# The low part of the turned weights moves ahead of the scan in VectorE's slot

## The chip, the core and the metric

The kernel runs on one core of one Trainium2 chip. A core has five engines with their own instruction queues: TensorE (PE in the profile, with its weight loads as PEld), VectorE (DVE), ScalarE (ACT), GpSimd (POOL) and SyncE (SP, which issues the DMAs). Each engine takes its instructions strictly in the order of its program; engines wait for each other by semaphores. The metric is the time of one execution on the device in microseconds.

## What is computed

One inference step of a small streaming encoder layer: 2048 prompt frames and 32 further frames, model width 1024. After an RMS norm and one input projection, half of the mixing width goes through stick-breaking attention (8 heads of 64), the other half through a chunked sliding-window attention; both are gated, joined, projected and added to the input. The part that matters here is the stick-breaking attention over the prompt:

```python
def stick_breaking(q, k, v, q_pos, k_pos):
    z = jnp.einsum('bqhd,bkhd->bhqk', q, k).astype(jnp.float32) * (HEAD_DIM ** -0.5)
    mask = k_pos[None, :] < q_pos[:, None]
    log_keep = jnp.where(mask, jax.nn.log_sigmoid(-z), 0.0)
    after = lax.cumsum(log_keep, axis=3, reverse=True) - log_keep
    w = jnp.where(mask, jnp.exp(jax.nn.log_sigmoid(z) + after), 0.0)
    return jnp.einsum('bhqk,bkhd->bqhd', w.astype(v.dtype), v)
```

Put without logarithms: the weight of a key is sigmoid(z) times the product of sigmoid(-z) over all later keys that the query may see. The kernel calls sigmoid(z) "take", sigmoid(-z) "keep", and the running product "kept".

## The kernel before

The program has stages one after the other: the norm, the two projection stages, the decode of the 32 further frames, and last the stick-breaking stage (`stick_breaking_stage`), which holds the change. That last stage runs two streams side by side on all engines. One is the attention. The other is the "flow": the gate projection and the output projection of the same rows, cut into matmul atoms that fill TensorE between the attention's instructions.

The attention is cut into units. A unit is one head, one block of 512 queries and one block of 512 keys. The queries are taken in four blocks, q = 0 to 3. In block q each head has q + 1 units: first the diagonal one (key block equal to query block, masked, so its tiles are 128, 256, 384 and 512 wide), then q full ones. A unit has four slots, numbered c over the whole stage, n = c mod 4 in the unit. The number of slots is 32 in phase 0 (q = 0), 64 in phase 1, 96 in phase 2 and 128 in phase 3, 320 in all. Some slots follow in which only the flow ends.

For slot c each score tile goes through these steps, written here with the line by which the profile names them:

- front(c), TensorE: the scores of 128 queries against the keys, into one of two PSUM tiles `c_score` (L1489, L1490; L1492 adds the mask).
- sigmoids(c), ScalarE: keep and take from the scores (L1343 into `f_keep`, L1346 into `cache_k_rows`).
- scan(c), VectorE: the running product of keep along the keys (L1424, `f_kept`). Its second tensor operand is a column of the score tile, so it also holds that tile.
- weigh(c), GpSimd: weight = take times kept (L1318, `c_weight`).
- turn(c), TensorE: transposes of the weights of a whole unit for 128 keys, into one of two PSUM tiles `c_turn` (L1501).
- back_hi(c), ScalarE: the high part of the turned weights, PSUM to SBUF (L1354, `c_w_hi`); back_lo(c), VectorE: the low part, turned weights minus the high part (L1432, `c_w_lo`).
- mix(c), TensorE: values times high part plus values times low part, summed in `c_o` (L1514, L1515). After the last unit of a head, `finish` on ScalarE (L1359) and then on VectorE (L1437) takes the sum out of `c_o`.

The order on every engine is written by hand as one loop over c, with the steps at fixed distances. In slot c TensorE does turn(c), front(c+8), the flow atoms (L1534 to L1536) and mix(c-3). ScalarE does finish, back_hi(c), sigmoids(c+8), then the flow's work: the high part of new weights (L1092), copies or sigmoids of the flow's sums (L1371, L1380) and of the gated rows (L1391). GpSimd does weigh(c+5) and two helpers. VectorE does scan(c+7), finish, back_lo(c), then the flow's work: the low part of gated rows (L1458, `XL` or `f_lo`), and what takes finished sums out of PSUM (L1443, L1451).

The waits that matter below are these. front(c) may start when sigmoids(c-2) and scan(c-2) are done, since it overwrites their score tile; so front(c+9), which stands behind turn(c+1) in TensorE's slot c+1, waits for scan(c+7). scan(c) waits for both sigmoids(c). back_hi(c) waits for turn(c), back_lo(c) for back_hi(c). turn(c) waits for back_lo(c-2). mix(c) waits for back_lo(c), and at the first slot of a head also for VectorE's finish of the head before.

```python
            def front(c):
                u, j = UNITS[c // QB], c % QB
                after(pe, take_ready, c - 1)
                after(pe, scanned, c - 1)
...
            def back_lo(c):
                u, n = UNITS[c // QB], c % QB
                dve.wait_ge(hi_ready, c + 1)
```

Of the kernel before, what the change touches and what calls it, by code (L numbers as in the profile page):

```python
# [36 lines left out]
def f32(ap):  # L37

    return ap.bitcast(F32)
# [430 lines left out]
def after(eng, signal, count):  # L470

    if count > 0:
        eng.wait_ge(signal, count)
# [474 lines left out]
SB_SLOTS = PHASE_START[NSB]  # L948
# [165 lines left out]
def stick_breaking_stage(nc, s, flow):  # L1114
# [13 lines left out]
    with ExitStack() as ctx:  # L1128
# [47 lines left out]
        def m_cols(b):  # L1176
            return SB + NS if b == 0 else SB
# [10 lines left out]
        def m_steps(c, lag):  # L1188

            return [n for n, slot in M_STEPS.items() if slot + lag == c]  # L1190
# [3 lines left out]
        def ended(c, lag=0):  # L1194

            return [p for p in pieces if p.end() + lag == c]
# [9 lines left out]
        def mix_home(b):  # L1206

            return 1 if b == NSB - 1 else 0
# [204 lines left out]
        @block.vector  # L1413
        def _(dve):
            def scan(c):
                u, j = UNITS[c // QB], c % QB
                dve.wait_ge(keep_ready, c + 1)
                dve.wait_ge(take_ready, c + 1)
                after(dve, weighted, c - 3)
                after(dve, scanned, c - 3)  # L1420
                n = u.width(j) + (0 if u.diagonal else 1)
                down = slice(n - 1, None, -1)
                above = 1.0 if u.diagonal else kept[:, j, 0:1]
                dve.tensor_tensor_scan(kept[:, j, down], keep[:, c % 2, down],  # L1424
                                       score[c % 2][:, 0:1].to_broadcast([P, n]), above,
                                       ALU.mult, ALU.bypass).then_inc(scanned, 1)
# [4 lines that stand above are left out]
                cols = slice(P * n if u.diagonal else 0, SB)  # L1431
                dve.tensor_tensor(w_lo[n][:, cols], turn_ps[c % 2][:, cols], f32(w_hi[n][:, cols]),  # L1432
                                  ALU.subtract).then_inc(lo_ready, 1)

            def finish(u):
                dve.wait_ge(o_lo_out, u.head + 1)
                dve.tensor_tensor(o_sum[u.e][0:HD, :], o_ps[0:HD, :], o_sum[u.e][HD:P, :],  # L1437
                                  ALU.add).then_inc(o_ready, 1)

            def silu(p):  # L1440
                n = gate_number[p.number]
                dve.wait_ge(sig_ready, n + 1)
                dve.tensor_tensor(part[n % 2][:, 0:p.cols], flow_ps[p.bank][:, 0:p.cols], part[n % 2][:, 0:p.cols],  # L1443
                                  ALU.mult).then_inc(flow_free[p.bank], 1)

            def residual(p):
                n = rows_number[p.number]
                dve.wait_ge(flow_ready, p.number + 1)
                dve.wait_ge(res_in[n % RES], 16 * (n // RES + 1))
                r = slice(0, P if p.kind == ROWS else NS)  # L1450
                dve.tensor_tensor(res[n % RES][r].rearrange("p j c -> p (j c)"), flow_ps[p.bank][r, :],  # L1451
                                  res[n % RES][r].rearrange("p j c -> p (j c)"), ALU.add).then_inc(flow_free[p.bank], 1)

            def mixed_lo(n):
                b, j = divmod(n, DT)
                dve.wait_ge(m_hi_ready, n + 1)
                hi, lo = (a[mix_home(b)][:, MIX_ORDER[j], 0:m_cols(b)] for a in (flow.hi, flow.lo))
                dve.tensor_tensor(lo, o_in[n % 2][:, 0:m_cols(b)], f32(hi), ALU.subtract).then_inc(m_lo_ready, 1)  # L1458

            dve.wait_ge(flow.cleared, 1)  # L1460
            for c in range(SLOT_0, SLOTS_ALL):
                number, n = divmod(c, QB)
                if 0 <= c + 7 < SB_SLOTS:
                    scan(c + 7)
                if n == 3 and 1 <= number <= len(UNITS) and UNITS[number - 1].last:
                    finish(UNITS[number - 1])
                if 0 <= c < SB_SLOTS:
                    back_lo(c)
                for m in m_steps(c, M_LO):
                    mixed_lo(m)  # L1470
                for p in ended(c, 1):
                    if p.kind == GATE:
                        silu(p)
                    elif p.kind in (ROWS, SROWS):
                        residual(p)
# [436 lines left out]
```

## Time and profile before

| | |
|---|---|
| median of 3 runs | 1629.51 us (1629.09 to 1634.06) |
| the profiled execution: its time, its span | 1632.45 us, 1630.6 us |
| busy over the span: PE, PEld | 1458.9 us (89%), 1217.1 us (75%) |
| busy over the span: DVE, ACT, POOL | 1034.8 us (63%), 905.9 us (56%), 598.1 us (37%) |
| stick-breaking stage, slots 0 to 319 | about 810 us to 1568 us of the span |

The span is the time from the first to the last instruction of the profiled execution. An engine's busy time counts the time in which it has an instruction of its own running; waits, branches and DMA issues are not in it. Matmul records overlap, since the engine takes the next matmul while the last one drains, so the start of a record says more than its end. A wait shown in brackets behind a row is the engine's idle time before that row, with the instruction that ended it, so far as the profile can tell.

### The profile page before, as it was taken

The page shows a single profiled execution, that of the slowest core. Times are in us where ns is not written, and L with a number is a line of the kernel's source. Part 1 is how long each engine was busy: PE and PEld are TensorE (multiplying, and loading weights), DVE is VectorE, ACT ScalarE, POOL GpSimd, SP SyncE. Part 2 cuts the span into 40 slices and gives each one's busy share as a digit, 9 for nine tenths or more (in the row PEclk, how much of TensorE's full clock was granted, in tenths as well). Part 3 has the DMA queues.
Part 4 walks back from the last instruction along what each step waited for, and adds up shares of the span by engine and source line. Part 5 has one row for each costly group of instructions (what it writes and reads, how often), then busy time and mean ns, then how long its engine had stood idle before and what let it go on. Part 6 is the DMA issues. An engine that isn't in the chain of part 4 may idle for free. (4 is left out here: it accounts for less than half of the span.)

```text
span 1630.6 us, 23640 instructions
## 1 busy us (share of the span) xinstructions
PE 1458.9 (89%) x7794; PEld 1217.1 (75%) x7794; DVE 1034.8 (63%) x1446; ACT 905.9 (56%) x1922; POOL 598.1 (37%) x497
## 2 busy tenths in 40 slices
PE   3698997999998898896799899989999998999989
PEld 2576785777777777775799789967888777877767
DVE  5355541656655655753467776678878799888841
ACT  7322222454543544452477666667777787777731
POOL 1010012120110120110455864557565677565742
PEclk9798897999898999997799999999999999999999
DMA  5034424443343342334587867666475555434533
GB/s 209 27 142 150 153 66 153 129 127 111 107 126 114 108 142 85 118 124 137 141 267 223 232 196 225 185 189 193 151 216 173 171 177 177 120 117 143 180 120 104
DMA packets 257981, 245.79 MB, mean 151 GB/s; under 512 B 21472, under 2 KB 190296, under 8 KB 257096
## 3 DMA queue, kind: packets, MB, share of 16 engines
q1 hardware_dynamic: 257864, 244.32, 49.4%
q8 instruction: 62, 1.02, 0.3%
q14 instruction: 55, 0.45, 0.1%
HBM read 163.74 MB, written 80.71 MB: 150 GB/s over the span
## 5 line engine op out<-in xcount | busy, mean ns | idle before, releaser
L1318 POOL TENSOR_TENSOR c_weight<-cache_k_rows,f_kept 128x512 f32<-128x512 f32 (+2 forms) x320 | 306.4, 984 | 91.7 <-PE c_turn L1501 79.3
L1424 DVE TENSOR_TENSOR_SCAN f_kept<-f_keep,f_kept,c_score 128x513 f32<-128x513 f32 x192 | 245.2, 1277 | 44.3 <-ACT cache_k_rows L1346 37.2
L1432 DVE TENSOR_TENSOR c_w_lo<-c_turn,c_w_hi 128x512 fp32r<-128x512 f32 (+1 forms) x320 | 191.9, 600 | 79.7 <-ACT c_w_hi L1354 76.8
L1354 ACT ACTIVATE c_w_hi<-c_turn 128x512 fp32r<-128x512 f32 (+1 forms) x320 | 171.4, 536 | 127.8 <-PE c_turn L1501 124.4
L1096 POOL TENSOR_TENSOR f_w_lo<-f_w_raw,f_w_hi 128x1024 fp32r<-128x1024 f32 x64 | 154.0, 2407 | 200.6 <-ACT f_w_hi L1092 200.5
L871 PE MATMUL b_ps<-XH,w_w_hi 128*128 128x512 f32 (+1 forms) x480 | 191.0, 398 | 6.6 <-DVE b_vwin L822 6.6
L1346 ACT ACTIVATE cache_k_rows<-c_score 128x512 f32<-128x512 f32 (+2 forms) x320 | 173.1, 541 | 31.7 <-POOL c_weight L1318 31.5
L873 PE MATMUL b_ps<-XH,w_w_lo 128*128 128x512 f32 (+1 forms) x480 | 184.0, 384 | 0.0
L872 PE MATMUL b_ps<-XL,w_w_hi 128*128 128x512 f32 (+1 forms) x480 | 183.9, 383 | 0.0
L1501 PE MATMUL c_turn<-ident,c_weight 128*128 128x128 f32 x1088 | 172.4, 274 | 4.9 <-POOL c_weight L1318 3.0
L1343 ACT ACTIVATE f_keep<-c_score 128x512 f32<-128x512 f32 (+2 forms) x320 | 171.1, 535 | 10.0 <-PE c_score L1492 5.2
L1501 PEld LDWEIGHTS c_turn<-ident,c_weight 128*128 128x128 f32 x1088 | 133.8, 141 | 37.1 <-POOL c_weight L1318 6.4
L248 POOL TENSOR_TENSOR w_w_lo<-w_w_raw,w_w_hi 128x1024 fp32r<-128x1024 f32 x18 | 44.5, 2470 | 317.9 <-ACT w_w_hi L243 317.9
L1489 PE MATMUL c_score<-f_k,f_q 128*128 128x512 f32 (+2 forms) x320 | 142.3, 445 | 15.5 <-DVE f_kept L1424 7.0
L1514 PE MATMUL c_o<-c_w_hi,f_v 128*128 128x512 f32 (+1 forms) x320 | 118.3, 370 | 16.0 <-issue 15.4
L1534 PE MATMUL c_flow<-XH,f_w_hi 128*128 128x272 f32 (+1 forms) x384 | 129.7, 338 | 0.0
L1424 DVE TENSOR_TENSOR_SCAN f_kept<-f_keep,c_score 128x128 f32<-128x128 f32 (+3 forms) x128 | 104.4, 817 | 35.3 <-ACT cache_k_rows L1346 30.5
L409 DVE RECIPROCAL a_inv<-a_root 128x512 f32<-128x512 f32 (+1 forms) x25 | 68.8, 2753 | 89.9 <-ACT a_root L359 89.8
L1535 PE MATMUL c_flow<-XL,f_w_hi 128*128 128x272 f32 (+1 forms) x384 | 124.8, 325 | 0.0
L1536 PE MATMUL c_flow<-XH,f_w_lo 128*128 128x272 f32 (+1 forms) x384 | 124.7, 325 | 0.0
L1490 PE MATMUL c_score<-f_k,f_q 128*128 128x512 f32 (+2 forms) x320 | 117.7, 368 | 0.0
L1515 PE MATMUL c_o<-c_w_lo,f_v 128*128 128x512 f32 (+1 forms) x320 | 117.4, 367 | 0.0
(227 smaller groups left out, 3251.6 us busy)
## 6 DMA issues: line engine op xcount, KB each, us to landing
f_k<-k_parts SPq DMA_DIRECT2D x80, 256.0 KB, 4.1
f_v<-v_parts SPq DMA_DIRECT2D x80, 256.0 KB, 2.7
f_q<-q_parts SPq DMA_DIRECT2D x64, 256.0 KB, 5.1
f_w_raw<-in_w_in SPq DMA_DIRECT2D x32, 512.0 KB, 4.1
f_w_raw<-in_w_out SPq DMA_DIRECT2D x32, 512.0 KB, 4.4
w_w_raw<-in_w_in SPq DMA_DIRECT2D x18, 512.0 KB, 5.3
x_rows<-in_x_prompt SPq DMA_DIRECT2D x4, 2048.0 KB, 10.1
b_qraw<-normT SPq DMA_DIRECT2D x32, 256.0 KB, 3.9
```

The lines of the kernel that those rows point to most:

```text
L871: pe.matmul(out, w.hi[c % 2][:, dt, :], xh, start=(dt == 0), stop=False)
L872: pe.matmul(out, w.hi[c % 2][:, dt, :], xl, start=False, stop=False)
L873: last = pe.matmul(out, w.lo[c % 2][:, dt, :], xh, start=False, stop=(dt == DT - 1))
L1096: pool.tensor_tensor(self.w_lo[j % 3][:], self.w_raw[j % 2][:], f32(self.w_hi[j % 3][:]), ALU.subtract).then_inc(self.w_lo_ready, 1)
L1318: pool.tensor_tensor(weight[:, u.number % 2, j, 0:n], take[:, j, 0:n], kept[:, j, 1:n + 1], ALU.mult).then_inc(weighted, 1)
L1343: act.activation(keep[:, c % 2, 0:n], score[c % 2][:, 0:n], ACT.Sigmoid, scale=-SCALE)\
L1346: act.activation(take[:, j, 0:n], score[c % 2][:, 0:n], ACT.Sigmoid, scale=SCALE)\
L1354: act.activation(w_hi[n][:, cols], turn_ps[c % 2][:, cols], ACT.Copy).then_inc(hi_ready, 1)
L1424: dve.tensor_tensor_scan(kept[:, j, down], keep[:, c % 2, down], score[c % 2][:, 0:1].to_broadcast([P, n]), above, ALU.mult, ALU.bypass).t ...
L1432: dve.tensor_tensor(w_lo[n][:, cols], turn_ps[c % 2][:, cols], f32(w_hi[n][:, cols]), ALU.subtract).then_inc(lo_ready, 1)
L1489: pe.matmul(out, flow.q[u.e][:, 0, P * j:P * j + P], keys, start=True, stop=False)
L1501: last = pe.transpose(turn_ps[c % 2][:, j * P:(j + 1) * P], weight[:, u.number % 2, j, n * P:(n + 1) * P], s.ident[:])
```

## The change

In VectorE's loop the scan of slot c+7 moves from the head of the slot to behind the finish and the low part of slot c. No instruction is added, none is taken away, no wait is written or removed, and the loops of the other four engines are the same.

```diff
             for c in range(SLOT_0, SLOTS_ALL):
                 number, n = divmod(c, QB)
-                if 0 <= c + 7 < SB_SLOTS:
-                    scan(c + 7)
                 if n == 3 and 1 <= number <= len(UNITS) and UNITS[number - 1].last:
                     finish(UNITS[number - 1])
                 if 0 <= c < SB_SLOTS:
                     back_lo(c)
+                if 0 <= c + 7 < SB_SLOTS:
+                    scan(c + 7)
                 for m in m_steps(c, M_LO):
                     mixed_lo(m)
```

The first place is on VectorE in phase 3, from the end of a head (slot 259) into the first full-width slots of the next (slots 260 to 262). The scan is printed here as SCALAR_TENSOR_TENSOR with `f_kept` as output. Before, in VectorE's program:

```order
1134 L1424 SCALAR_TENSOR_TENSOR f_kept<-f_keep,f_kept,c_score 128x513
1135 L1437 TENSOR_TENSOR c_o_sum<-c_o,c_o_sum 64x512
1136 L1432 TENSOR_TENSOR c_w_lo<-c_turn,c_w_hi 128x128
1137 L1424 SCALAR_TENSOR_TENSOR f_kept<-f_keep,f_kept,c_score 128x513
1138 L1432 TENSOR_TENSOR c_w_lo<-c_turn,c_w_hi 128x512
1139 L1424 SCALAR_TENSOR_TENSOR f_kept<-f_keep,f_kept,c_score 128x513
1140 L1432 TENSOR_TENSOR c_w_lo<-c_turn,c_w_hi 128x512
```

With the change, the same stretch of VectorE's program, from the finish (L1437) on:

```order
1134 L1437 TENSOR_TENSOR c_o_sum<-c_o,c_o_sum 64x512
1135 L1432 TENSOR_TENSOR c_w_lo<-c_turn,c_w_hi 128x128
1136 L1424 SCALAR_TENSOR_TENSOR f_kept<-f_keep,f_kept,c_score 128x513
1137 L1432 TENSOR_TENSOR c_w_lo<-c_turn,c_w_hi 128x512
1138 L1424 SCALAR_TENSOR_TENSOR f_kept<-f_keep,f_kept,c_score 128x513
1139 L1432 TENSOR_TENSOR c_w_lo<-c_turn,c_w_hi 128x512
1140 L1424 SCALAR_TENSOR_TENSOR f_kept<-f_keep,f_kept,c_score 128x513
```

The rows alternate as before, but each pair has turned round: the scan (266, 267, 268) that stood ahead of the finish or of the low part of its slot (259, 260, 261) now stands behind it.

The second place is on TensorE at slots 260 and 261, the engine that waits for the scan; its program is the same before and after. L1501 opens a slot (turn), L1489 and L1490 are front, L1534 to L1536 a flow atom, L1514 and L1515 mix:

```order
5487 L1501 MATMUL c_turn<-ident,c_weight 128x128 x4
5488 L1489 MATMUL c_score<-f_k,f_q 128x512
5489 L1490 MATMUL c_score<-f_k,f_q 128x512
5490 L1534 MATMUL c_flow<-XH,f_w_hi 128x512
5491 L1535 MATMUL c_flow<-XL,f_w_hi 128x512
5492 L1536 MATMUL c_flow<-XH,f_w_lo 128x512
5493 L1514 MATMUL c_o<-c_w_hi,f_v 128x384
5494 L1515 MATMUL c_o<-c_w_lo,f_v 128x384
5495 L1501 MATMUL c_turn<-ident,c_weight 128x128 x4
5496 L1489 MATMUL c_score<-f_k,f_q 128x512
```

Nothing moved here. Row 5496 is the first matmul of front(269), which needs scan(267); row 5487 is turn(260), which back_hi(260) and back_lo(260) need.

## Rows read from the trace of the kernel before

**Rows 1.** The page's second part: TensorE's busy tenths and granted clock in 40 slices.
```profile
PE   3698997999998898896799899989999998999989
PEclk9798897999898999997799999999999999999999
```

**Rows 2.** Windows of phases 0 to 3: length, busy PE, PEld, DVE, ACT, POOL, clock.
```profile
810.00:882.00 72.00, 71.34 (x539) 68.43 (x539) 52.15 (x85) 52.36 (x124) 41.32 (x42) 1.00 0.86 252
882.00:1061.00 179.00, 174.23 (x1117) 155.67 (x1115) 126.87 (x161) 121.09 (x256) 108.55 (x89) 1.00 0.74 210
1061.00:1291.00 230.00, 218.58 (x1173) 180.24 (x1171) 181.40 (x226) 169.97 (x336) 140.70 (x120) 0.99 0.60 180
1291.00:1568.00 277.00, 259.69 (x1403) 211.24 (x1401) 240.11 (x288) 214.51 (x423) 181.39 (x154) 1.00 0.50 152
```

**Rows 3.** The windows of back_hi alone (L1354): one for each slot.
```profile
1291.00:1568.00 277.00, 71.37 (x128) 1.00 0.50 152
```

**Rows 4.** The timeline of slots 260 and 261: start, duration, engine, line.
```profile
1441.10 1.27 DVE L1424 TENSOR_TENSOR_SCAN f_kept<-f_keep,f_kept,c_score 128x513 f32<-128x513 f32 x1
...
1441.50 0.60 PE L1501 MATMUL c_turn<-ident,c_weight 128*128 128x128 f32 x4
...
1442.14 0.60 ACT L1354 ACTIVATE c_w_hi<-c_turn 128x512 fp32r<-128x512 f32 x1 [0.92 <-PE c_turn L1501]
...
1442.77 0.69 DVE L1432 TENSOR_TENSOR c_w_lo<-c_turn,c_w_hi 128x512 fp32r<-128x512 f32 x1 [0.39 <-ACT c_w_hi L1354]
...
1443.45 0.60 PE L1501 MATMUL c_turn<-ident,c_weight 128*128 128x128 f32 x4
...
1443.80 1.28 DVE L1424 TENSOR_TENSOR_SCAN f_kept<-f_keep,f_kept,c_score 128x513 f32<-128x513 f32 x1 [0.34 <-ACT cache_k_rows L1346]
1443.80 0.48 PE L1489 MATMUL c_score<-f_k,f_q 128*128 128x512 f32 x1
```

**Rows 5.** VectorE's next row in the same timeline.
```profile
1445.00 0.67 DVE L1432 TENSOR_TENSOR c_w_lo<-c_turn,c_w_hi 128x512 fp32r<-128x512 f32 x1
```

**Rows 6.** The timeline at a place where front stood waiting for a scan.
```profile
1343.07 1.27 DVE L1424 TENSOR_TENSOR_SCAN f_kept<-f_keep,f_kept,c_score 128x513 f32<-128x513 f32 x1
...
1344.44 0.30 PE L1489 MATMUL c_score<-f_k,f_q 128*128 128x128 f32 x1
```

**Rows 7.** TensorE's waits, 810 to 1568 us: total, times, longest.
```profile
PE c_o L1514 <- issue: 15.4, 17, 2.0
PE c_score L1489 <- DVE f_kept L1424: 7.0, 11, 1.9
...
PE c_turn L1501 <- DVE c_w_lo L1432: 1.7, 2, 1.6
```

**Rows 8.** The timeline around the finish of slot 259, VectorE.
```profile
1438.87 1.28 DVE L1424 TENSOR_TENSOR_SCAN f_kept<-f_keep,f_kept,c_score 128x513 f32<-128x513 f32 x1 [0.27 <-issue]
1440.18 0.68 DVE L1437 TENSOR_TENSOR c_o_sum<-c_o,c_o_sum 64x512 f32<-64x512 f32 x1
```

**Rows 9.** The same stretch, ScalarE's finish.
```profile
1438.86 0.60 ACT L1359 ACTIVATE c_o_sum<-c_o 64x512 f32<-64x512 f32 x1
```

**Rows 10.** The same stretch, TensorE's first mix of the new head.
```profile
1440.97 0.47 PE L1514 MATMUL c_o<-c_w_hi,f_v 128*128 128x512 f32 x1 [0.87 <-issue]
```

**Rows 11.** Groups by form on ScalarE, 810 to 1568 us: the flow's weights.
```profile
L1092 ACT ACTIVATE f_w_hi<-f_w_raw 128x1024 fp32r<-128x1024 f32 x54 | 57.8, 1071 | 0.0
```

**Rows 12.** Groups by form on VectorE, 810 to 1568 us.
```profile
L1424 DVE TENSOR_TENSOR_SCAN f_kept<-f_keep,f_kept,c_score 128x513 f32<-128x513 f32 x192 | 245.2, 1277 | 44.3 <-ACT cache_k_rows L1346 37.2 <-issue 5.3 <-POOL c_weight L1318 0.7
...
L1458 DVE TENSOR_TENSOR XL<-c_o_in,XH 128x512 fp32r<-128x512 f32 x16 | 17.8, 1115 | 0.0
```

**Rows 13.** The window of the projection and decode stages, columns as in the windows above.
```profile
490.00:780.00 290.00, 245.27 (x1239) 201.08 (x1238) 163.97 (x311) 125.80 (x313) 37.12 (x25) 0.90 0.41 121
```

**Rows 14.** TensorE's timeline at 471 us, with the clock at its low level.
```profile
471.37 0.63 PE L871 MATMUL b_ps<-XH,w_w_hi 128*128 128x512 f32 x1
471.80 0.63 PE L872 MATMUL b_ps<-XL,w_w_hi 128*128 128x512 f32 x1
```

## The prediction

> **What bounds the kernel now.** I read the page's slices first. From the 21st on, where the stick-breaking stage runs, TensorE is busy eight or nine tenths and its clock stands at nine tenths or more in nearly every slice [rows 1]. The windows of the four phases then give each engine's share: in phase 3 TensorE is busy 259.69 of 277 us, VectorE 240.11, ScalarE 214.51, GpSimd 181.39, at a clock of 1.00, the 2.4 GHz level [rows 2]. So TensorE sets the pace and idles little, with VectorE close behind. Phase 3 has 128 slots [rows 3]; by the slot counts of the code a slot takes 2.25 us in phase 0 (72/32), 2.80 in phase 1 (179/64), 2.40 in phase 2 (230/96) and 2.16 in phase 3 (277/128).
>
> The timeline of slot 260 shows the order in time that the change upsets [rows 4]. turn(260) ends at 1442.10 (1441.50 + 0.60). VectorE has been scanning slot 267 since 1441.10, ahead of that turn, and is done at 1442.37. back_hi(260) runs on ScalarE from 1442.14 to 1442.74, back_lo(260) on VectorE from 1442.77 to 1443.46. TensorE begins front(269) at 1443.80, behind turn(261). front(269) needs scan(267), which was done 1.43 us earlier: that is the slack of the scan today, and it is why TensorE waited for a scan only 11 times, 7.0 us in all, in the whole stage [rows 7].
>
> **What the change removes, adds and moves.** Nothing is added or removed; each scan goes behind one low part, so VectorE's busy time stays. What counts is a wait that gets a new position. back_lo(c) waits for back_hi(c), which waits for turn(c). Queued behind this wait there now stands scan(c+7), whose own inputs are long ready, and front(c+9) waits for it on TensorE, with a flow atom, mix and the next turn queued behind front. So a chain is made: turn(c), back_hi(c), back_lo(c), scan(c+7), front(c+9). VectorE never runs ahead of TensorE's current slot any more.
>
> Its length from the end of turn(c) for full-width tiles, from the rows of slot 260: 0.04 to back_hi, 0.60 for it, 0.03 to back_lo, 0.69 for it [rows 4]; then the scan, 1.28 [rows 12], which may start 0.08 before the record of the low part ends, as the low part at 1445.00 did behind a scan ending at 1445.08 [rows 4, 5]; then 0.10 from the end of a scan to the front that waits for it (1343.07 + 1.27 = 1344.34, front at 1344.44) [rows 6]. Sum: 0.04 + 0.60 + 0.03 + 0.69 - 0.08 + 1.28 + 0.10 = 2.66 us.
>
> TensorE wants to begin front(c+9) earlier: one slot after turn(c) ended, less the 0.25 us by which front's record starts before the end of the turn's (1444.05 - 1443.80) [rows 4]. That is 2.00 us in phase 0, 2.55 in phase 1, 2.15 in phase 2, 1.91 in phase 3. Late by 2.66 less these: 0.11, 0.51 and 0.75 us in phases 1, 2 and 3. (In slot 260 itself: 2.66 against 1.70, 0.96 late.) In phase 0 all slots are diagonal and their tiles mostly narrower; only the first slot of each unit has the full length, about 0.6 late, 8 times, 5 us.
>
> A stall is not paid in each slot. If front(c+9) is late, turn(c+2) is late by as much, so slot c+2 hands its chain on late too; but slot c+1's chain started before, with turn(c+1) on time, and its scan comes while TensorE still works off the delay. Two slots thus take one chain (2.66) plus TensorE's work from front(c+9) to the end of turn(c+2), and the delay is paid once in two slots. In phase 3: 64 x 0.75 = 48 us; in phase 2: 48 x 0.51 = 24.5; in phase 1: 32 x 0.11 = 3.5; phase 0: 5. Together 81 us.
>
> Against this stands a gain. TensorE's largest wait in the stage is ahead of the first mix of a head, 17 times, 15.4 us, which the profile puts to "issue" [rows 7]. The timeline shows what it is: ScalarE's finish ended at 1439.46 [rows 9], but VectorE was in a scan until 1440.15 and began its finish at 1440.18 [rows 8]; the mix followed at 1440.97 after 0.87 us of idle time [rows 10]. With the finish ahead of the scan some 0.7 us of that goes, in all 11 us of the 15.4. About half of such idle time lies in the stretch that the new chain covers anyway, so I take 6 us off.
>
> Two corrections I can only bound. Downwards: the diagonal slots of phases 1 to 3 have narrower tiles, so their chain is shorter. If none of them were late, only the full-width slots would count: 48 x 0.75 + 32 x 0.51 + 16 x 0.11 = 54 us. Upwards: what stands ahead of back_hi on ScalarE or of back_lo on VectorE now lies in the chain, where today the scan's slack hides it. The weights' high parts are 54 of 1.07 us [rows 11]. In a stalled slot of some 2.55 us ScalarE has 2.55 - 3 x 0.60 = 0.75 left, so each is 0.3 too long, 17 us, half of them on the path: 8. The gated rows' low parts on VectorE take 1.12 us [rows 12]; with 32 of them and 2.55 - 1.97 = 0.58 free, 17 us, half: 8. And slots are uneven: slot 260 is 0.21 later than phase 3's mean, and where a slot is long nothing is paid back. I let unevenness and queues (some +16 and more) and narrow tiles (-27 at most) cancel, and keep 81 - 6 = 75 us.
>
> A rule of the Trainium skill would make less of it. In this row TensorE's busy time is 94% of phase 3 but the weight loads' 211.24 us only 76% [rows 2]. The page "Perfetto Trace Analysis", section "Identifying the Most-Contended Engine", holds matmul busy time a bad measure of TensorE's headroom and would judge it, besides the FLOP rate, by the busy share of the weight loads. By the loads TensorE would have (277 - 211.24)/128 = 0.51 us free in each slot of phase 3, and only 0.24 of the 0.75 would hurt. By the rows above I don't take that: the engine is in order, and the front that is late begins right behind the turn today.
>
> **The profiled execution** took 1632.45 us, 2.9 above the median of 1629.51. 1632.45 + 75 = 1707.5, on the median's footing 1704.6; I say 1706.
>
> **The rivals.**
> *Queues in full* (upwards): each weight and gated row ahead of the chain counts whole (34 us rather than 16), and all slots are late like slot 260 (64 x 0.96 + 48 x 0.72 = 96 for phases 3 and 2, for 72.5): 81 + 24 + 34 = 139 at most, about 1768. For it: VectorE is 87% busy in phase 3, with little room. Against it: a slower pace gives every other engine more time.
> *Only the full-width slots, and the whole finish gain*: 54 - 15 = 39, 1668. For it: the diagonal slots hold today's longest idle stretches, which absorb a late scan.
> *TensorE has room behind its busy figure*: 64 x 0.24 = 15 us in phase 3, in phase 2 (230 - 180.24)/96 = 0.52 covers the 0.51; less the finish gain, about 1635 to 1645. Against it: the 0.25 of overlap between turn and front is all that the records show.
> *The clock falls.* In the stage before, TensorE is busy 245.27 of 290 us (85%) and its clock is 0.90, a fifth of the time at 1.2 GHz [rows 13]; there, matmuls of 512 columns start 0.43 apart [rows 14]. Stalled, phase 3 would be busy about 80%. A fifth of 850 us at a pace of some 3.8 us a slot (2.03 of TensorE's work nearly doubled) rather than 2.55 costs 170 x 0.33 = 56 us more: about 1762. Against it: the idle pieces are each under 1 us here, and phase 3 kept 1.00 with 17 us idle. The skill's page "TensorE: Matmul & The Clock Gate", section "A second HAM failure mode: psum-queue depth-cycling", reports a kernel whose frequent short idles between groups of matmuls did make the clock swing; no run here shows that so far.
> *Faster*: one mechanism, the finish. If the scan still comes in time, the earlier finish alone acts and takes 11 to 15 us: about 1617. It decides if a slot, less 0.25, is longer than 2.66 us, so from 2.9 us a slot; phase 1 with 2.80 comes near, phases 2 and 3 are far from it. That low parts come earlier gains nothing: turn waited for one twice, 1.7 us [rows 7].
> *No change*: gain and stall cancel, 1630.
>
> **How the numbers follow.** The forecast, 1690 to 1735, has 0.50; queues in full (1735 to 1770) 0.18; only full-width slots (1655 to 1690) 0.18; TensorE's room 0.04; the clock 0.04; faster 0.04; no change 0.02. Within 0.3%, about 5 us, a measurement of this kernel cannot tell a change from none. Slower by more: 0.94; within: 0.02; faster: 0.04. The range takes the two neighbours and the clock: 1665 to 1766.
>
> **What would show it.** Right: in full-width slots of phase 3 the scan starts behind the low part of its slot, about 1.3 us after the turn ended, and ends near 2.6; front starts 0.1 behind the scan; idle time before L1489 put to the scan rises from 7 us to some 70 or 80, nearly all in phases 2 and 3; VectorE waits for the high part in most slots, and its waits for sigmoids (37.2 us before the full-width scan [rows 12]) vanish; the idle ahead of the first mix of a head shrinks; pitch of phase 3 near 2.55 us, phase 1 almost as before; clock still 1.00. Wrong: front starts before its scan's expected end, or the idle time lies before turn or mix, or the clock in phases 2 and 3 drops.

## The result and the profile after

The changed kernel takes 1707.13 us (median of 4 runs, 1703.48 to 1712.92) against 1630.72 for the kernel before (median of 4 runs). The ratio is 1.0469, 95% interval 1.0435 to 1.0504: slower by 76.4 us. The prediction was 1706 with a range of 1665 to 1766.

The page after, its first and second part; the rows that answer to [rows 1] are the last two:

```profile
span 1704.9 us, 23640 instructions
...
PE 1492.7 (88%) x7794; PEld 1223.3 (72%) x7794; DVE 1020.0 (60%) x1446; ACT 922.3 (54%) x1922; POOL 601.2 (35%) x497
...
PE   4699997989989988977999999899999888888879
PEclk9898998999989999988999999999999999999999
```

The number of instructions is the same, and the clock stays at nine tenths or more through the whole stage. The windows of phases 0 to 3 after, columns as in [rows 2]; each begins and ends at the first turn of a phase to within 1 us:

```profile
808.00:886.00 78.00, 74.15 (x541) 68.91 (x540) 49.35 (x84) 53.24 (x124) 41.54 (x41) 1.00 0.84 234
886.00:1075.00 189.00, 181.31 (x1113) 158.68 (x1112) 119.98 (x161) 123.58 (x257) 108.52 (x88) 0.98 0.69 198
1075.00:1329.00 254.00, 228.44 (x1170) 181.38 (x1169) 178.28 (x226) 174.14 (x336) 141.48 (x121) 0.99 0.55 163
1329.00:1643.00 314.00, 276.44 (x1405) 214.53 (x1404) 238.21 (x289) 223.13 (x423) 183.33 (x154) 1.00 0.46 135
```

Against 72, 179, 230 and 277 us the phases grew by 6, 10, 24 and 37 us, together 77: the whole loss lies in this stage. VectorE's busy time is the same or less (238.21 for 240.11 in phase 3), so the engine whose order changed does no more work than before.

TensorE's waits in the stage after (total, times, longest), to be read against [rows 7]:

```profile
PE c_score L1489 <- DVE f_kept L1424: 58.2, 101, 3.4
PE c_score L1489 <- issue: 7.6, 20, 1.1
...
PE c_o L1514 <- issue: 2.5, 6, 0.6
```

VectorE's waits in the same stretch, first after and then the same two rows before (810 to 1568 us):

```profile
DVE c_w_lo L1432 <- ACT c_w_hi L1354: 216.1, 236, 4.6
DVE c_o_sum L1437 <- ACT c_o_sum L1359: 31.7, 30, 2.5
```

```profile
DVE c_w_lo L1432 <- ACT c_w_hi L1354: 76.8, 114, 4.0
...
DVE c_o_sum L1437 <- ACT c_o_sum L1359: 9.3, 14, 1.6
```

front's wait for the scan rose from 7.0 us to 58.2, and the wait ahead of a head's first mix fell from 15.4 to 2.5. VectorE's waits are now all for ScalarE: for its high parts, and for its part of the finish. The same slot 260 as in [rows 4], timeline of the kernel after:

```profile
1500.07 0.60 PE L1501 MATMUL c_turn<-ident,c_weight 128*128 128x128 f32 x4
...
1500.70 0.60 ACT L1354 ACTIVATE c_w_hi<-c_turn 128x512 fp32r<-128x512 f32 x1
...
1501.33 0.69 DVE L1432 TENSOR_TENSOR c_w_lo<-c_turn,c_w_hi 128x512 fp32r<-128x512 f32 x1 [0.70 <-ACT c_w_hi L1354]
...
1501.94 1.27 DVE L1424 TENSOR_TENSOR_SCAN f_kept<-f_keep,f_kept,c_score 128x513 f32<-128x513 f32 x1
...
1502.32 0.60 PE L1501 MATMUL c_turn<-ident,c_weight 128*128 128x128 f32 x4
...
1503.36 0.47 PE L1489 MATMUL c_score<-f_k,f_q 128*128 128x512 f32 x1 [0.44 <-DVE f_kept L1424]
...
1504.83 0.60 PE L1501 MATMUL c_turn<-ident,c_weight 128*128 128x128 f32 x4
```

The chain stands here row by row: turn(260) ends at 1500.67, high part, low part, scan(267) to 1503.21, front(269) at 1503.36, which is 2.69 us behind the turn (the prediction's chain: 2.66). Without the stall front would have begun 0.25 us before turn(261) ended, at 1502.67; it came 0.69 later. The bracket shows only 0.44 of that, since the record of the turn still counts as busy while it drains. With a quarter of a microsecond hidden so in each of the 121 waits of front above, that makes some 30 us (an estimate). It is most of what TensorE's busy time in the four phases rose by with the same matmuls, from 723.8 us to 760.3, and it is why the idle time in the waits is less than the loss.

### The profile page after: what moved, and what is told of

Its sections match the earlier page's. It is cut to its first block, busy times and chain, and to the rows that moved or that the text cites. A ratio compares the mean times of both kernels' runs of the same rounds, so it can differ in the third digit from the quotient of the medians.

```text
span 1704.9 us, 23640 instructions
## 1 busy us (share of the span) xinstructions
PE 1492.7 (88%) x7794; PEld 1223.3 (72%) x7794; DVE 1020.0 (60%) x1446; ACT 922.3 (54%) x1922; POOL 601.2 (35%) x497
## 4 chain that ended last, share of the span: by engine, by line
PE 31%; DVE 8%; issue 7%; ACT 4%; POOL 3%; DMA 1%; DVEq 0%; SPq 0%; POOLq 0%; ACTq 0%
DVE f_kept L1424 7%; PE c_flow L1534 5%; PE c_flow L1535 5%; PE c_flow L1536 5%; PE c_score L1489 4%; PE c_turn L1501 4%; PE c_score L1490 2%; ACT c_w_hi L1354 2%; PE c_o L1514 2%; PE c_o L1515 2%; POOL c_weight L1318 2%; POOL c_o_in L1325 1%; POOL f_w_lo L1096 1%; PE c_flow L1549 1%; DVE c_w_lo L1432 1%
## 5 line engine op out<-in xcount | busy, mean ns | idle before, releaser
L1354 ACT ACTIVATE c_w_hi<-c_turn 128x512 fp32r<-128x512 f32 (+1 forms) x320 | 171.0, 535 | 151.9 <-PE c_turn L1501 149.7
L1489 PE MATMUL c_score<-f_k,f_q 128*128 128x512 f32 (+2 forms) x320 | 140.9, 440 | 72.7 <-DVE f_kept L1424 58.2
L1501 PE MATMUL c_turn<-ident,c_weight 128*128 128x128 f32 x1088 | 171.9, 273 | 0.1
L1501 PEld LDWEIGHTS c_turn<-ident,c_weight 128*128 128x128 f32 x1088 | 134.6, 141 | 29.8 <-DVE c_w_lo L1432 1.0
L248 POOL TENSOR_TENSOR w_w_lo<-w_w_raw,w_w_hi 128x1024 fp32r<-128x1024 f32 x18 | 44.5, 2471 | 315.6 <-ACT w_w_hi L243 315.6
L1489 PEld LDWEIGHTS c_score<-f_k,f_q 128*128 128x128 f32 x320 | 60.5, 189 | 113.6 <-issue 84.0
L1534 PE MATMUL c_flow<-XH,f_w_hi 128*128 128x272 f32 (+1 forms) x384 | 130.2, 339 | 0.0
L1536 PE MATMUL c_flow<-XH,f_w_lo 128*128 128x272 f32 (+1 forms) x384 | 125.3, 326 | 0.0
L1514 PE MATMUL c_o<-c_w_hi,f_v 128*128 128x512 f32 (+1 forms) x320 | 117.8, 368 | 3.1 <-issue 2.5
L1490 PE MATMUL c_score<-f_k,f_q 128*128 128x512 f32 (+2 forms) x320 | 117.7, 368 | 0.0
L1515 PE MATMUL c_o<-c_w_lo,f_v 128*128 128x512 f32 (+1 forms) x320 | 117.4, 367 | 0.0
```

What stands on the lines that cost most here:

```text
L1354: act.activation(w_hi[n][:, cols], turn_ps[c % 2][:, cols], ACT.Copy).then_inc(hi_ready, 1)
L1489: pe.matmul(out, flow.q[u.e][:, 0, P * j:P * j + P], keys, start=True, stop=False)
L1501: last = pe.transpose(turn_ps[c % 2][:, j * P:(j + 1) * P], weight[:, u.number % 2, j, n * P:(n + 1) * P], s.ident[:])
L1534: pe.matmul(out, flow.w_hi[j % 3][:, dt, :], xh, start=(nth == 0), stop=False)
L1536: last = pe.matmul(out, flow.w_lo[j % 3][:, dt, :], xh, start=False, stop=(nth == DT - 1))
```

## The experiments

**The theory**: the scan, put behind the low part's wait, holds the score tile that front two slots on needs, so each pair of slots must take turn, high part, low part, scan and then TensorE's work. **Its rivals**: each slot pays its own share; the late scan hurts elsewhere (GpSimd's weights, ScalarE, VectorE's own pace); the finish matters.

### The new order in some slots only

The edit to the kernel before, for every fourth slot; for the second run the condition reads `n % 2 == 0`:

```diff
+                late = n == 0
-                if 0 <= c + 7 < SB_SLOTS:
+                if 0 <= c + 7 < SB_SLOTS and not late:
                     scan(c + 7)
                 ...
                 if 0 <= c < SB_SLOTS:
                     back_lo(c)
+                if 0 <= c + 7 < SB_SLOTS and late:
+                    scan(c + 7)
```

> The changed order only in the first slot of each unit (80 of 320 slots), the order of before in all other slots, the finish included. Theory (a late scan delays TensorE by its whole lateness if the next slot's is not late as well, so the loss is counted once in two slots): the lateness of the 80 first slots by the trace of before adds up to 47 us (2.66 us of chain less the time from the end of turn(c) to front(c+9)), so about 1677. Rival (each slot with the new order costs its equal share): a quarter of the 77 us that the change cost, so about 1650.

> The changed order in slots 0 and 2 of each unit (160 of 320), the order of before in slots 1 and 3, the finish included. Theory (lateness is paid once in two slots): nearly the whole loss comes back, since no two neighbouring slots carry the chain: the lateness of the even slots adds up to 74 us by the trace of before, some of it covered by the idle time ahead of the finish, so 1690 to 1705. Rival (equal shares): half of 77 us, about 1669.

Measured: 1674.98 us for every fourth slot (1.0278 of before, 1.0253 to 1.0304) and 1707.64 for the even ones (1.0476, 1.0446 to 1.0507), against 1630.46. A quarter of the slots costs 44.5 us, more than half of the loss; half of them costs 77.2 us, all of it. Equal shares are ruled out: the even slots alone cost as much as all slots. Either the delay is paid once in two slots, whether or not the slot between is late as well, or the odd slots would cost nothing by themselves. A run with the odd slots alone was not made, but the traces speak for the first. In the kernel before, 2.66 us less the time from the end of turn(c) to front(c+9), added up where it is above zero, gives 61 us for the even slots of the full-width units and 52 for the odd ones; the two kinds together cost about half of that sum (57.8 us, next section). And in the changed kernel a third of TensorE's idle time ahead of front(c+9) belongs to odd c (21 of 68 us, the smallest pieces counted in). TensorE's waits with the even slots (a moved line: front is L1492 here):

```profile
PE c_score L1492 <- DVE f_kept L1424: 74.2, 99, 3.5
PE c_o L1517 <- issue: 7.6, 16, 0.9
```

As many waits as with all slots changed (99 and 101), and more time in them.

### Diagonal and full-width units

The edit, written against the run with every fourth slot, for the full-width units; the second run has it without the `not`:

```diff
-                late = n == 0
+                late = 0 <= c < SB_SLOTS and not UNITS[number].diagonal
```

> The changed order only in the 192 slots of full-width units, the order of before in the 128 slots of diagonal units (their finish included). Theory, as the prediction counted (lateness from the mean pace of a phase, narrow tiles not late): 48 x 0.75 + 32 x 0.51 + 16 x 0.11 = 54 us, so about 1684. Rival (a slot's share is the same whatever its kind): 192/320 of 77 us, 46 us, about 1676; the other rival (diagonal slots are late as well and carry a good part of the loss): under 1670.

> The changed order only in the 128 slots of diagonal units (the finish of a head lies in one of them and goes ahead of the scan), the order of before in the full-width slots. Theory (diagonal units have narrow tiles, a long fourth slot that takes up a late scan, and the finish that comes earlier): 5 to 12 us above the kernel before, 1635 to 1642. Rival (equal shares): 128/320 of 77 us, 31 us, about 1661.

Measured: 1687.86 us for the full-width slots (1.0355, 1.0338 to 1.0372) and 1650.77 for the diagonal ones (1.0126, 1.0108 to 1.0145), against 1630.04. The full-width slots cost 57.8 us where the theory's count was 54 and equal shares 46. The diagonal ones cost 20.7, between the theory's 5 to 12 and equal shares' 31, so both missed there. The two parts add up to 78.5, the whole. The windows of phases 1 and 3 with the full-width slots and then with the diagonal ones, columns as in [rows 2] (179 and 277 us before):

```profile
879.00:1064.00 185.00, 178.87 (x1116) 157.37 (x1115) 120.42 (x160) 122.95 (x256) 108.70 (x88) 0.99 0.70 203
...
1314.00:1624.00 310.00, 272.14 (x1406) 213.97 (x1405) 238.32 (x290) 221.38 (x423) 182.53 (x154) 1.00 0.46 136
```

```profile
884.00:1065.00 181.00, 175.97 (x1119) 156.07 (x1118) 124.39 (x161) 121.98 (x257) 109.29 (x90) 1.00 0.72 208
...
1304.00:1588.00 284.00, 264.63 (x1403) 212.20 (x1403) 239.25 (x289) 216.54 (x423) 181.71 (x154) 1.00 0.50 148
```

Narrow tiles shorten the chain, but the first three slots of a diagonal unit are short too: in phases 2 and 3 of the kernel before they take 1.74 to 2.30 us from the end of one turn to the end of the next (medians over the eight heads), and the fourth 3.2. The long fourth slot doesn't pay all of the others' delay back.

### The finish alone ahead of the scan

```diff
-                if 0 <= c + 7 < SB_SLOTS:
-                    scan(c + 7)
                 if n == 3 and 1 <= number <= len(UNITS) and UNITS[number - 1].last:
                     finish(UNITS[number - 1])
+                if 0 <= c + 7 < SB_SLOTS:
+                    scan(c + 7)
                 if 0 <= c < SB_SLOTS:
                     back_lo(c)
```

> The kernel before, with VectorE's finish of a head moved ahead of the scan of the same slot; the low part stays behind the scan. Theory (the idle time ahead of the first mix of a head is the wait for VectorE's finish, which stands behind a scan): 0.7 us at each of some 16 places, so 10 to 15 us less than the kernel before, about 1616 to 1620, and the idle time before L1514 falls from 15.4 us to under 4. Rival (that idle time belongs to something else, or comes back at another wait): 1630, no change.

Measured: 1626.89 us against 1630.46, ratio 0.9983 (0.9970 to 0.9996): a gain of some 3 us, not 10 to 15. TensorE's waits, and VectorE's, in the stage:

```profile
PE c_score L1489 <- DVE f_kept L1424: 8.8, 11, 2.8
PE c_o L1514 <- issue: 7.7, 15, 1.5
```

```profile
DVE c_o_sum L1437 <- ACT c_o_sum L1359: 48.1, 30, 3.2
```

The wait ahead of the first mix halved (15.4 to 7.7), so half of it was VectorE's finish. But VectorE now stands 48.1 us (9.3 before) waiting for ScalarE's part of the finish, with the scan queued behind, and most of the gain came to nothing. In the profiled executions the four phases take 760 us here and 758 before, so the traces show no gain in the stage, and the 3 us rest on the medians alone. In which later wait each piece went wasn't settled.

### Taking the wait in front away

Two ways. The first gives the scan another unused operand and drops front's wait, in the changed order:

```diff
-                                       score[c % 2][:, 0:1].to_broadcast([P, n]), above,
+                                       keep[:, c % 2, down], above,
...
                 after(pe, take_ready, c - 1)
-                after(pe, scanned, c - 1)
```

> The changed kernel, but the scan takes keep itself as its unused second operand in place of a column of the score tile, and front no longer waits for the scan. The result is the same. Theory (the loss is TensorE's wait in front for the scan, through the score tile): most of the 77 us comes back, 1620 to 1645, with ScalarE's keep waiting for the scan in its place, where there is room. Rival (the late scan hurts through GpSimd's weigh, through ScalarE's keep tile or because VectorE itself is too slow in the new order): 1690 to 1710. Both operands from SBUF may make the scan slower; the duration of L1424 tells.

Measured: 1699.68 us (1.0435, 1.0409 to 1.0462). That is in the rival's range and far from the theory's. No row of TensorE's waits names the scan any more; but the wait ahead of a head's first mix is 40.9 us now, and ScalarE's keep stands waiting for scans that still read its tile:

```profile
ACT f_keep L1343 <- DVE f_kept L1424: 108.6, 120, 3.4
```

The full-width scan in VectorE's groups of this run:

```profile
L1424 DVE TENSOR_TENSOR_SCAN f_kept<-f_keep,f_kept 128x513 f32<-128x513 f32 x192 | 329.4, 1716 | 0.0
```

It takes 1.72 us instead of 1.28, so the run cannot show what the order costs without the wait. Its reference, the order of before with the same edit:

> The order of before with the scan's second operand taken from keep and front free of the scan, as in the run e3_free_after, of which it is the reference. That run came out at 1699.7 us with scans of 1.72 us instead of 1.28. Theory (its time is that of the slow scan on VectorE, not of the order): this run is also far above the kernel before, 1670 to 1700. Rival (the changed order costs the same without the wait in front): about 1630, so that the order alone would cost some 70 us again.

Measured: 1691.62 us (1.0370, 1.0350 to 1.0389). This edit alone costs 61 us; with it the changed order costs 8 us more. That is what the theory of this second run says, but with VectorE so much slower in both it is weak evidence.

The second way keeps the scan as it is and gives front one slot of room: three score tiles and three keep tiles, for which the flow gives up one of its three PSUM banks.

```diff
-        self.bank, self.turn = number % 3, number // 3
+        self.bank, self.turn = number % 2, number // 2
...
-        score = [ctx.enter_context(nc.psum_tensor(f"c_score{h}", [P, SB], F32)) for h in range(2)]
+        score = [ctx.enter_context(nc.psum_tensor(f"c_score{h}", [P, SB], F32)) for h in range(3)]
...
-                after(pe, take_ready, c - 1)
-                after(pe, scanned, c - 1)
+                after(pe, take_ready, c - 2)
+                after(pe, scanned, c - 2)
```

keep gets a third buffer, every `c % 2` of score and keep becomes `c % 3`, ScalarE's wait for the scan becomes `c - 2`, the flow has two banks, and its second transposing step of the 32 further frames moves to slot 98.

> The kernel before with three score tiles and three keep tiles instead of two; front(c+9) then waits for scan(c+6), and so does ScalarE's keep. The PSUM bank is taken from the flow, which has two instead of three, and one small transposing step of the flow moves from slot 95 to slot 98. It is the reference for the next run. Both theories: the flow may lose some time with two banks, 1630 to 1660.

> The changed kernel with the same three score tiles, three keep tiles and two flow banks. Theory (the loss is the wait of front, two slots ahead, for the score tile that the late scan holds): with one slot more of room the scan, about 2.66 us behind its turn, is in time at a pace of 2.2 us, so the run is within 10 us of its reference with the order of before. Rival (the lateness of scans hurts through GpSimd's weights or through VectorE's own pace): 50 us or more above its reference.

Measured: 1629.79 us with the order of before (1.0001, 0.9989 to 1.0013) and 1625.94 with the changed order (0.9979, 0.9963 to 0.9995). The run with the order of before shows that the rest of the edit costs nothing. The 77 us are gone, all of them, with VectorE's changed order kept and every scan still behind its low part. TensorE's waits with the changed order (front is L1492, mix L1517):

```profile
PE c_o L1517 <- issue: 13.1, 16, 2.2
...
PE c_score L1492 <- DVE f_kept L1427: 2.5, 7, 0.6
```

front waits 2.5 us for the scan instead of 58.2. GpSimd's wait for the scan, in the changed kernel and then with three tiles:

```profile
POOL c_weight L1318 <- DVE f_kept L1424: 58.5, 49, 3.2
```

```profile
POOL c_weight L1321 <- DVE f_kept L1427: 45.8, 47, 3.1
```

This settles it against two rivals, GpSimd's weights and VectorE's own pace. The scan is as late as in the changed kernel: in the full-width slots it ends 2.77 us behind the end of its turn on average, there 2.53. GpSimd sees it late too, and it costs nothing, since the tile isn't wanted yet: front(c+9) begins before scan(c+7) has ended in 160 of 183 such slots.

The third rival, ScalarE's keep tile, is not told apart by this run, since keep got its third tile in the same edit; in 58 of the 183 slots keep(c+9) begins before the end of scan(c+7). In the changed kernel it is not what binds: keep(c+9) follows front(c+9), which has already waited for that scan, and ScalarE's waits there name no scan:

```profile
ACT f_keep L1343 <- PE c_score L1490: 48.4, 91, 1.8
ACT f_keep L1343 <- PE c_score L1492: 17.7, 35, 1.9
```

So the wait in front is where the loss arises. Whether a third score tile alone would take it away was not run.

### The scan one slot further ahead

The edit to the changed kernel:

```diff
-                if 0 <= c + 7 < SB_SLOTS:
-                    scan(c + 7)
+                if 0 <= c + 8 < SB_SLOTS:
+                    scan(c + 8)
```

> The changed order (finish, low part, scan), but the scan behind low part c is that of slot c+8 rather than c+7. VectorE's program then has a low part ahead of each scan as in the changed kernel, and each scan still comes before the low part of the slot after, as in the kernel before. Theory (not the neighbourhood counts but which turn the scan stands behind: front(c+9) then needs scan(c+7), which stands behind the low part of slot c-1): the loss is gone, 1625 to 1635. Rival (VectorE loses by having the wait for the high part right ahead of a scan, whichever scan it is): 1680 or more.

Measured: 1638.45 us (1.0052, 1.0026 to 1.0079). The attention's steps on VectorE stand then in the same order as before the change, and only the flow's steps fall behind a scan. Nearly all of the loss is gone; the 8 us that stay put the run outside the theory's 1625 to 1635 and were not traced to their cause. Since this is nearly the order of before again, the run adds little against the rivals on its own.

### The best version

Three score tiles, three keep tiles and two flow banks as above, with the finish ahead of the scan and the low part behind it. The edit to the three-tile kernel with the order of before:

```diff
+                if n == 3 and 1 <= number <= len(UNITS) and UNITS[number - 1].last:
+                    finish(UNITS[number - 1])
                 if 0 <= c + 7 < SB_SLOTS:
                     scan(c + 7)
-                if n == 3 and 1 <= number <= len(UNITS) and UNITS[number - 1].last:
-                    finish(UNITS[number - 1])
```

> Three score tiles, three keep tiles and two flow banks, and VectorE's order finish, scan, low part. Theory (with a slot of room the scan has no place of its own to keep, and what is left is the wait for the finish): between the same kernel with the changed order, 1626 us, and 12 us less, 1614 to 1626. Rival (the idle time ahead of the first mix comes back elsewhere, as it did with two score tiles): no better than 1626.

Measured: 1620.77 us against 1630.04, ratio 0.9937 (0.9919 to 0.9955): faster than both kernels, by 9 us (0.6%) and by 86. The wait ahead of the first mix in the three-tile kernel with the order of before, and here:

```profile
PE c_o L1517 <- issue: 20.5, 19, 2.7
```

```profile
PE c_o L1517 <- issue: 12.6, 16, 2.1
```

Against that kernel (1629.79) the earlier finish is the only change: with a slot of room for the scan it brings some 9 us, and the wait falls by 8. Against the three-tile kernel with the changed order (1625.94) the wait is almost the same (13.1); where those 5 us come from wasn't read.

## Why the prediction was right

**The mechanism** was as forecast: the scan behind the low part, front 2.69 us behind the turn in slot 260 (2.66 forecast), the loss as TensorE's wait in front. The three score tiles show that this wait is the loss; the even slots, with the lateness of the odd ones, show that it is paid once in two slots, the step of the working that halves the sum.

**The terms.** Phase 0: 5 us forecast, 6 measured. Phase 2: 24.5 and 24. Phase 3: 48 and 37, too much. Phase 1: 3.5 and 10, too little. The measured ones have the finish gain in them, the forecast ones don't. The runs by kind of slot show where the two errors lie. In phase 3 the full-width slots cost 33 us, where 36 were counted, and the diagonal ones 7 instead of 12: the count gave every slot the lateness of a full-width one at the mean pace. In phase 1 the full-width slots cost 6 us, where 1.8 were counted: there their chain was longer than 2.66 us. In the trace after, the high part began 0.23 us behind the turn's end (0.04 in slot 260) and front(c+9) 3.0 us behind it, means over 32 slots. These two errors cancel in part, as the bounded corrections of the prediction were taken to do; that the sum (75) comes within 2 us of the measured 76.4 is luck, and so is a part of phase 2's agreement (there the full-width slots alone cost 20, where 16 were counted). The full-width slots alone were put at 54 us and measured at 57.8.

**The finish gain** was put at 6 us. Its wait was read rightly (15.4 us fell to 2.5), but alone it brought only 3 us where 11 to 15 were forecast: the step that took the idle time for time won was too high, since VectorE's finish first has to wait for ScalarE's. That the new chain covers about half of the idle time was right: with the even slots, where the finish stays behind the scan, the wait fell to 7.6 us as well. What the finish brought inside the changed kernel no run shows.

**The rivals.** The clock did not fall: 0.98 to 1.00 in all phases, nearly all of the time the 2.4 GHz level, though TensorE in phase 3 is busy 276.44 of 314 us. So the warning of the Trainium skill ("TensorE: Matmul & The Clock Gate", the section on psum-queue depth-cycling) did not come true here, where TensorE's 75 us of idle time in the four phases are 172 pieces, 9 of them over 1 us. (In the run with the order of before and the operand from keep, 77 us of idle time are 54 pieces, 34 of them over 1 us, and there the granted clock is 0.95 in phases 2 and 3.) That TensorE has room behind its busy figure, by the share of its weight loads (the Trainium skill, "Perfetto Trace Analysis", section "Identifying the Most-Contended Engine"), would have made the loss some 15 us; 76 were measured, so here, for a wait inside an engine's strict order, the rows were the better guide. Queues in full was 61 us too high, only the full-width slots 39 too low.

**What the prediction said of the waits** held, with some sizes off: idle time before L1489 put to the scan was to be 70 or 80 us and is 58.2 (65.8 with what is put to "issue"), because a stall begins under the draining turn. A slot of phase 3 was to take near 2.55 us and takes 2.45 (314/128), and phase 1, which was to stay almost as before, grew by 10 us. VectorE's waits for sigmoids ahead of the full-width scan vanished, as forecast (37.2 us to none):

```profile
L1424 DVE TENSOR_TENSOR_SCAN f_kept<-f_keep,f_kept,c_score 128x513 f32<-128x513 f32 x192 | 244.2, 1272 | 0.0
```

## What to carry to other kernels

On an in-order engine a step that is ready must not stand behind a step that waits for the current slot, if someone else wants the ready one's buffer soon: look not at the engine's load but at what stands behind the wait. With two buffers such a delay was paid once in two turns here, and thinning it out to every second turn saved nothing; a third buffer removed it whole. And idle time ahead of a step is not a gain in hand: see first what the step that ends it would itself wait for.

## What was not expected of the hardware

The scan with both operands in SBUF is slowed by GpSimd, and slows GpSimd, which the scan with one operand in PSUM does not show. In the run with the operand from keep and the order of before, VectorE's and GpSimd's rows at one place of the timeline:

```profile
1398.77 1.27 DVE L1424 TENSOR_TENSOR_SCAN f_kept<-f_keep,f_kept 128x513 f32<-128x513 f32 x1
1399.87 2.40 POOL L1096 TENSOR_TENSOR f_w_lo<-f_w_raw,f_w_hi 128x1024 fp32r<-128x1024 f32 x1 [1.31 <-ACT f_w_hi L1092]
...
1400.54 2.81 DVE L1424 TENSOR_TENSOR_SCAN f_kept<-f_keep,f_kept 128x513 f32<-128x513 f32 x1
...
1402.23 2.01 POOL L1318 TENSOR_TENSOR c_weight<-cache_k_rows,f_kept 128x512 f32<-128x512 f32 x1
```

The first scan ran with GpSimd idle for nearly all of its time and took 1.27 us. The second began while GpSimd was at a weight split, ended 1.08 us after that (1403.35 against 1402.27), and took 2.81 in all; the weigh behind it took 2.01 us, where it takes 1.12 on average in the kernel before. In the mean the full-width scans rose to 1.71 us and GpSimd's full-width weigh to 1.63:

```profile
L1424 DVE TENSOR_TENSOR_SCAN f_kept<-f_keep,f_kept 128x513 f32<-128x513 f32 x192 | 327.8, 1707 | 33.4 <-ACT cache_k_rows L1346 30.8 <-issue 2.1
```

```profile
L1318 POOL TENSOR_TENSOR c_weight<-cache_k_rows,f_kept 128x512 f32<-128x512 f32 x224 | 359.2, 1625 | 37.7 <-PE c_turn L1500 34.2 <-DVE f_kept L1424 3.5
```

The Trainium skill's page "SBUF — State Buffer", section "SBUF: two separate sides", says that a VectorE operation with two SBUF inputs and a GpSimd operation that reads SBUF lock one pair of ports for a whole instruction, and the later one waits; these rows agree. So do the 192 full-width scans of the run taken together: the 17 with GpSimd busy for less than a tenth of their time took 1.28 us on average, the 127 with GpSimd busy for more than six tenths 1.86 and up to 3.41. In the kernel before, 40 and 106 scans are of these two kinds, and both kinds took 1.28.

Taking the unused operand from keep and freeing front of the scan with it cost 61 us in the order of before; what the lock alone costs of that no run shows, since the granted clock fell too (0.95 in phases 2 and 3, where it was 0.99 and 1.00):

```profile
1064.00:1318.00 254.00, 226.47 (x1170) 185.88 (x1169) 217.77 (x225) 170.19 (x336) 190.35 (x120) 0.95 0.55 163
1318.00:1633.00 315.00, 273.31 (x1402) 220.37 (x1401) 286.73 (x287) 216.82 (x422) 251.67 (x155) 0.95 0.46 134
```

The column of the score tile in PSUM is what spares the kernel before this, at the price that the scan holds that tile.
